# A new order of the steps in the attention stage of a hybrid decoder block

## The diff under test

Only the list of steps for the eight groups is changed; no instruction is added or removed, and no tile or semaphore is another. In a group's turn, the scores of the second next unit (SC a+2) stand ahead of the next group's first transposes instead of behind them. The PT and PV steps stand mostly in pairs (PT 3 ahead of PV 0; PV 2 with PV 3; the next group's PT 0 with PT 1). The NS of a group moves from the end of its own turn to the middle of the next turn, and AO of the group before moves from behind PT 3 to behind the NS and the scores. EX (a+1) comes after PT 4 instead of ahead of it, N steps and the piece of W change place too, and the last group's NS stands behind the loop.

```diff
@@ -102,13 +102,12 @@
     for g in range(GROUPS_AT):
         a = 2 * g + 2
         more, soon = g < GROUPS_AT - 1, g < GROUPS_AT - 2
-        s += ([("SC", a + 1)] if more else []) + [("PT", g, 2), ("PV", g, 0), ("PT", g, 3)] + ([("AO", g - 1)] if g else [])
-        s += [("PV", g, 1)] + ([("EX", a + 1)] if more else []) + [("PT", g, 4), ("W", 16 + g // 4, g % 4), ("PV", g, 2)]
-        s += [("N", a)] if more else []
-        s += ([("PT", g + 1, 0)] if more else []) + ([("SC", a + 2)] if soon else []) + [("PV", g, 3)]
+        s += ([("SC", a + 1)] if more else []) + [("PT", g, 2)] + ([("N", a)] if more else []) + [("PT", g, 3), ("PV", g, 0), ("PV", g, 1), ("PT", g, 4)]
+        s += ([("EX", a + 1)] if more else []) + ([("NS", a - 4), ("NS", a - 3)] if g else []) + ([("SC", a + 2)] if soon else []) + ([("AO", g - 1)] if g else [])
+        s += [("PV", g, 2), ("PV", g, 3)] + ([("N", a + 1), ("PT", g + 1, 0), ("PT", g + 1, 1)] if more else [])
         s += [("MA", g // 2 - 1)] if g and g % 2 == 0 else []
-        s += ([("PT", g + 1, 1)] if more else []) + ([("EX", a + 2)] if soon else []) + ([("N", a + 1)] if more else [])
-        s += [("PV", g, 4), ("NS", 2 * g), ("NS", 2 * g + 1)]
+        s += ([("EX", a + 2)] if soon else []) + [("W", 16 + g // 4, g % 4), ("PV", g, 4)]
+    s += [("NS", 2 * GROUPS_AT - 2), ("NS", 2 * GROUPS_AT - 1)]
     s += [("AO", GROUPS_AT - 1), ("MA", GROUPS_AT // 2 - 1), ("W", 18), ("W", 19)]
     s += [("Y", i) for i in range(4)] + [("E",)]
     return s
```

## The program it belongs to

```python
proj = einsum('bsd,dc->bsc', rms_norm(h, norm_w), w_in)
q, k, v = rope(at_q), rope(at_k), at_v                 # 8 heads of 64
for window, dilation in ((128, 1), (512, 4), (2048, 16)):
    o_i, lse_i = dilated_window_attention(q, k, v, window, dilation)
mix_w = softmax(stack(lses), axis=0)
o_at = sum(mix_w * stack(outs), axis=0) * silu(at_z)
h = h + concat([o_hg, o_at]) @ w_out
out = rms_norm(h, final_norm_w)
```

## Baseline

| | |
|---|---|
| median of 3 runs | 539.13 us (538.3 to 539.44) |
| the profiled execution's own time | 538.31 us |
| its span on the slowest core | 536.5 us |
| spans of the eight cores | 528.3 to 536.5 us |
| PE, PEld busy | 501.2 us (93%), 470.5 us (88%) |
| DVE busy | 284.8 us (53%) |
| ACT busy | 197.7 us (37%) |
| POOL busy | 152.0 us (28%) |
| chain that ended last | PE 88%, DVE 4%, DMA 3%, ACT 3% |

### Profiler output for the unedited kernel

One profiled execution on the slowest core, in us unless ns is written; L12 is line 12 of the kernel. 1 busy time (PEld: TensorE's weight loads), 2 busy tenths in 40 slices (PEclk: granted clock), 3 DMA queues, 4 the chain that ended last, 5 costly groups with the idle time before them and its releaser, 6 DMA issues.

```text
span 536.5 us, 8805 instructions; the slowest of 8 cores (528.3 to 536.5 us)
## 1 busy us (share of the span) xinstructions
PE 501.2 (93%) x3596; PEld 470.5 (88%) x3596; DVE 284.8 (53%) x593; ACT 197.7 (37%) x366; POOL 152.0 (28%) x146
## 2 busy tenths in 40 slices
PE   0399899999999999999999999999999989999995
PEld 0289798989999988989999998998999988889895
DVE  0758685821794594410494730395442266787614
ACT  4374646342511221222422120041323267676542
POOL 0663131335710000103703030070341202323381
PEclk9999999999998998999998989999999999999999
DMA  8979191034500000004810140467377991200312
GB/s 230 301 258 272 44 272 42 1 70 122 163 21 2 1 1 1 1 2 106 223 45 1 38 119 1 145 235 194 117 220 192 239 263 44 80 0 1 136 62 78
DMA packets 26807, 58.31 MB, mean 109 GB/s; under 512 B 3216, under 2 KB 4880, under 8 KB 26512
## 3 DMA queue, kind: packets, MB, share of 16 engines
q1 hardware_dynamic: 26768, 57.76, 37.4%
HBM read 47.52 MB, written 6.55 MB: 101 GB/s over the span
## 4 chain that ended last, share of the span: by engine, by line
PE 88%; DVE 4%; DMA 3%; ACT 3%; issue 1%; POOL 1%; SPq 0%; POOLq 0%; ACTq 0%; DVEq 0%
PE bank L513 12%; PE bank L514 12%; PE bank L515 12%; PE bank L567 5%; PE bank L569 5%; PE bank L568 5%; PE bank L528 4%; PE bank L529 4%; PE bank L527 4%; PE bank L758 3%; PE bank L778 3%; PE bank L654 3%; DMA xtok<-in_x_tok 2%; PE bank L796 2%; PE bank L609 2%; PE bank L798 1%
## 5 line engine op out<-in xcount | busy, mean ns | idle before, releaser
L1012 POOL TENSOR_TENSOR w_lo<-w_raw,w_hi 128x512 fp32r<-128x512 f32 x80 | 104.4, 1327 | 158.4 <-ACT w_hi L839 141.1
L513 PE MATMUL bank<-w_hi,xh 128*128 128x256 f32 x224 | 64.7, 289 | 0.0
L514 PE MATMUL bank<-w_lo,xh 128*128 128x256 f32 x224 | 64.1, 286 | 0.0
L515 PE MATMUL bank<-w_hi,xl 128*128 128x256 f32 x224 | 64.1, 286 | 0.0
L839 ACT CAST w_hi<-w_raw 128x512 fp32r<-128x512 f32 x80 | 47.2, 620 | 41.5 <-DMA w_raw<-in_w_all 40.9
L513 PEld LDWEIGHTS bank<-w_hi,xh 128*128 128x128 f32 x224 | 43.7, 195 | 0.2 <-issue 0.2
L515 PEld LDWEIGHTS bank<-w_hi,xl 128*128 128x128 f32 x224 | 43.7, 195 | 0.0
L514 PEld LDWEIGHTS bank<-w_lo,xh 128*128 128x128 f32 x224 | 43.7, 195 | 0.0
L567 PE MATMUL bank<-xh,w_hi 128*128 128x512 f32 x96 | 39.8, 415 | 2.9 <-POOL xl L1012 2.9
L568 PE MATMUL bank<-xl,w_hi 128*128 128x512 f32 x96 | 38.9, 405 | 0.0
L569 PE MATMUL bank<-xh,w_lo 128*128 128x512 f32 x96 | 38.9, 405 | 0.0
(11 more groups left out here) (219 smaller groups left out, 1431.2 us busy)
## 6 DMA issues: line engine op xcount, KB each, us to landing
w_raw<-in_w_all SPq DMA_DIRECT2D x80, 256.0 KB, 4.4
xtok<-in_x_tok SPq DMA_DIRECT2D x16, 512.0 KB, 9.6
x_raw<-in_x_cols SPq DMA_DIRECT2D x12, 512.0 KB, 12.0
ks<-keys SPq DMA_DIRECT2D x16, 336.0 KB, 11.1
keys<-turned SPq DMA_DIRECT2D x8, 512.0 KB, 4.1
b_raw<-in_x_cols SPq DMA_DIRECT2D x4, 512.0 KB, 12.0
qd<-turned SPq DMA_DIRECT2D x16, 128.0 KB, 2.7
tab<-in_rope SPq DMA_DIRECT2D x1, 1344.0 KB, 7.4
```

The costliest lines, as they stand in the source:

```text
L513: nc.tensor.matmul(dst, a_hi, b_hi, start=(k == 0), stop=False)
L514: nc.tensor.matmul(dst, a_hi, b_lo, start=False, stop=False)
L515: last = nc.tensor.matmul(dst, a_lo, b_hi, start=False, stop=(k == KT - 1))
L1012: return nc.gpsimd.tensor_tensor(dst, a, b, op)
```

## Timing with the edit

The kernel now needs 0.86% less time.

The changed kernel takes 534.53 us (median of four executions; 534.03 us without the one of 583.07 us) against 538.71 us before. Without that one the ratio is 0.9914 with a 95% interval of 0.9888 to 0.9940: faster by 0.9%, where 0.6% was forecast, and inside the range.

The account below looks back on a forecast made before the run. TensorE was taken to set the attention stage's pace, so only its waits could be won: 1.2 + 1.2 + 1.4 = 3.8 us, less 0.6 us for new waits. 539.1 - 3.2 gave about 535.9 us, range 533.9 to 538.2 us.

Parts of the forecast that it names:

- TensorE sets the pace of the stage: Attention stage: in a stretch of 10 us TensorE is busy for 9.60 us, VectorE for 7.84 and ScalarE for 7.06.
- the stage's gain reaches the end: After the attention stage: the output projection follows on a full TensorE, so the 3.2 us should reach the kernel's end.
- the waits for exponentials: Transposes in the attention stage wait three times for the exponential, 1.2 us in all; all of it was taken to go.
- waits for low parts: Products in the first and last groups wait for the probabilities' low part, 1.7 us; 1.2 us of it was counted as won.
- VectorE to be behind in the first group: First group of the attention stage: VectorE is behind there, so 0.6 us were taken off for new short waits.
- the third term: TensorE's changes from transposes to products: pairs save two a group, 16 in all, about 0.09 us each, 1.4 us.
- The late second product: On TensorE the first product after a transpose starts 0.21 us before the next, about 0.09 us more than within a run.
- The 0.6 us taken off for new waits: First group of the attention stage: an allowance of 0.6 us, subtracted from the gain, for new short waits.
- The feared case: VectorE's queue takes second scores late by 1.0 us in seven groups: 7 us lost, about 543 us; slower had 0.08.

## Review

### Why the prediction was right on the time, and wrong in its terms

The forecast was 535.9 us with a range of 533.9 to 538.2 us; the measured median is 534.53 us (534.03 us without the slowest execution). The direction and the main mechanism were right: TensorE sets the pace of the stage, the change takes away its waits, and the stage's gain reaches the end. The stretch from the second scores ahead of the first group's turn to the start of the output projection on TensorE went from 69.04 to 64.25 us, and the time behind it stayed at 28.7 and 28.5 us. In what follows the first turn is that of the first of the eight groups, the middle turns are the next five, and the last two groups come after them; the last but one has no second scores any more.

**The main cause.** On TensorE, steps that don't need a late result now stand ahead of the step that does, and on VectorE the low part that TensorE waits for stands ahead of the gates. Read from start to start, the waits that went make up about 4.5 of the 4.8 us: some 2.5 us for exponentials and 2.0 us for low parts, where the forecast had 1.2 us for each. The rest came already with the scores alone moved (2.3 us won, 1.9 us of waits gone) and isn't explained.

- The forecast took the waits for exponentials to go, at 1.2 us. They did, but the term was too small. The trace lists 0.40 us for such a wait, from the modelled end of a matmul; from start to start 0.56 us are lost, and shorter ones, of 0.17 us three times in the middle turns and of 0.3 us in the first, aren't listed at all. With the scores alone moved ahead of the transposes in the old order, the stretch fell by 2.3 us, and the five middle turns took 42.14 us, as in the full change (42.28 us), against 44.05 us before.
- The forecast took 1.2 of the 1.7 us of waits for low parts. All of it went, and from start to start it was more: 1.1 us in the first turn and 0.9 us in the last, where the gates' 1.24 us on VectorE stood ahead of the low part of batch 4. The forecast took VectorE to be behind in the first group, but there VectorE sat idle for 0.90 us waiting for ScalarE's high part, which stood behind a table load of 1.28 us and an exponential. With the gates and the matmuls that spread the reciprocals of the sums put back where they were, the first and the middle turns kept what they had won, and the last two groups lost all of it again (14.14 us, against 14.09 us before): a gap of 0.9 us ahead of the last products, and a listed 0.3 us for an exponential. The stretch grew by 1.5 us.
- The step that failed is the third term, 1.4 us for 16 fewer changes from transposes to products, at 0.09 us each. There is no such cost. With the pairs undone, so that batches of transposes and of products alternate again, the five middle turns have ten such changes more and took 42.21 us against 42.28 us, where the forecast's price would have made them 0.9 us longer. The late second product is the transposes' own time, which shows only once they stop: the chain counts 0.44 us for four of them alone and 0.87 us for eight in a row.

Before, in the chain that ended last (start, us, what):

```profile
477.43 0.44 PE bank L778 x4
478.59 0.44 PE bank L778 x4
```

After, in the same view:

```profile
472.37 0.87 PE bank L777 x8
475.12 0.87 PE bank L777 x8
```

- The pairs are worth something all the same, by another way: with them undone the stretch grew by 1.2 us, 0.62 us in the first turn and 0.66 us in the last two groups, and waits for an exponential are listed there, of 0.40 and 0.66 us. A pair puts a second batch of products, 0.7 us, ahead of the transposes. Where the scores cover the exponential this is worth nothing; where they don't, in the first turn and once there are no more second scores, it is the cover.
- The 0.6 us taken off for new waits were not needed: after the change no new wait is listed.
- The feared case, VectorE's queue falling behind in every turn, did not come: it was busy for 52.6 of the stretch's 69.0 us before and for 53.0 of 64.3 us after, and no new wait of TensorE for it is listed.

So the sum came near the result by luck: one term that wasn't there (1.4 us) stood in for two that were too small. The effects of the single moves can't be added up either. The scores alone gave 2.3 us, and putting sums and gates back or undoing the pairs cost 1.5 and 1.2 us, 5.0 us in all; but the 1.1 us of the first turn's low part is in none of the three, and undoing the pairs opens waits that the old order had only in part. The 1.1 us came with another move: in the old order with the scores ahead, the products of batch 2 behind them and the last gates later, the first turn took 9.74 us, against 10.90 us before and 10.51 us with the scores alone moved. That order, without pairs, won 3.8 of the 4.8 us. Not explained either is about 0.1 us a turn between kinds of work: middle turns alternate between 8.51 and 8.31 us with the scores alone moved and between 8.60 and 8.24 us in the full change, the same sum by another split.

How much work TensorE gets through is read better from its weight loads than from its matmul records, whose shown ends overlap. Windows of the middle turns (us, busy us of PE, PEld, DVE, ACT, POOL with instructions, granted clock, DMA share, GB/s), before:

```profile
450.00:490.00 40.00, 39.19 (x292) 36.02 (x291) 31.90 (x69) 26.83 (x49) 11.90 (x15) 1.00 0.10 28
```

The same window after:

```profile
450.00:490.00 40.00, 40.00 (x307) 37.82 (x306) 34.28 (x71) 26.83 (x49) 13.41 (x16) 1.00 0.08 27
```

The middle turns became 4% shorter (42.28 against 44.05 us). Matmul busy time shows half of that, 2% (39.19 to 40.00 us), and weight loads show 5% (36.02 to 37.82 us). The Trainium skill says in Perfetto Trace Analysis, Identifying the Most-Contended Engine, that matmul busy time is not a good measure of how near TensorE is to its limit and that the busy share of weight loads is one to use instead; these windows agree.

### What to carry to other kernels

On an engine that takes its work in order, look at each wait for what stands right behind it and needs nothing of the late result; moving that ahead took nothing from any engine here, and one move of the scores gave 2.3 us. Look at the first and last turns by themselves: they lack the work that covers waits in the middle, and more than half of this gain lay there. Measure gaps on TensorE from start to start, and count a late start after a change of work as a cost only if the same work in longer runs is really quicker.

### What the runs showed that was not expected

Between fixed points on TensorE the stage repeats within 0.06 us on eight cores, also where the spans of the cores differ by 22 us (524.6 to 546.3 us with the pairs undone); cut by turns it told differences of 0.1 us where the kernel's time varied by over 1 us. And transposes in a row start 0.11 us apart (a row of four lasts 0.60 us, 0.27 us of it the last one, and eight cost 0.87 us), but the product behind them is shown only 0.03 us after the last one's start: of the 0.44 us of four, 0.36 us lie ahead of the first product's shown start, and the other 0.08 us show as a late second product, which is what the forecast took for a cost.
